# Experts ordered by token count with 128, 64 or 32 slots, and gate and up weights in 8 KB runs

### Which function is being tuned?

```python
def hier_moe(x, wg, bg, we, be, w_gate, w_up, w_down):
    ...
    pg_top, g_sel = lax.top_k(pg, 1)
    ...
    top_v, top_i = lax.top_k(le_sel, TOP_K)
    q = jax.nn.softmax(top_v, axis=-1) * pg_top
    ...
    for g in range(N_GROUPS):
        h = jax.nn.silu(jnp.einsum("btd,edf->btef", x, w_gate[g])) * jnp.einsum("btd,edf->btef", x, w_up[g])
        y = y + jnp.einsum("btef,efd->btd", h * w_full[:, :, g, :, None], w_down[g])
    return y
```

### What was edited?

The experts no longer go in fixed pairs. Experts 0 and 1 come first with 64 slots each; meanwhile VectorE orders the other 30 by token count on chip, and SyncE reads the order before it issues their loads. The two experts with most tokens get 128 slots, the next four 64, the other 24 get 32, in units that mix them. A 128-slot expert uses TensorE undivided, a 32-slot expert four column groups of 32. Scatter is now done for each expert, with as many row groups as it has column groups. Items remain for tokens beyond an expert's slots; they are loaded after the last expert. The rows of gate and up are assigned to partitions so that each partition reads 8 KB in one run; the tokens are written in the matching order of columns. All loops over experts are unrolled. The load of the first layer norm's gain and shift is issued later, and the split of the first weight chunk comes after that of the activations.

```diff
+UNITS = [(64, 2)] + [(32, 4), (128, 1), (32, 4), (64, 2), (32, 4)] * 2
+FIXED = UNITS[0][1]
+RANKED = EXPERTS - FIXED
+FIRST_RANK = {128: 0, 64: 2, 32: 6}
...
+def seats():
+    ranks, out = dict(FIRST_RANK), []
+    for u, (slots, n) in enumerate(UNITS):
+        for lane in range(n):
+            rank = None
+            if u:
+                rank = ranks[slots]
+                ranks[slots] += 1
+            out.append((u, slots, lane, lane == n - 1, rank))
+    return out
...
-        w_gate_v = io["exp_w_gate"].rearrange("l g e (q k p) f -> (l g e) q p k f", p=P, k=KP)
-        w_up_v = io["exp_w_up"].rearrange("l g e (q k p) f -> (l g e) q p k f", p=P, k=KP)
+        w_gate_v = io["exp_w_gate"].rearrange("l g e (q p k) f -> (l g e) q p k f", p=P, k=KP)
+        w_up_v = io["exp_w_up"].rearrange("l g e (q p k) f -> (l g e) q p k f", p=P, k=KP)
...
+            for x, (u, slots, lane, last, rank) in enumerate(SEATS):
+                expert = x
+                if rank is not None:
+                    if x == FIXED:
+                        sp.wait_ge(order_ready, 1)
+                    expert = sp.value_load(order[0:1, rank:rank + 1], min_val=0, max_val=EXPERTS - 1)
+                for j in range(PIECES):
+                    k = PIECES * x + j
+                    s = (k + FIRST_SLOT) % RING
+                    if k < RING - MIX_SLOTS:
                         continue
+                    if k < RING:
+                        if s < RAW:
+                            sp.wait_ge(w_lo_ready, 2 * (len(in_cols) + OUT_CHUNKS - RAW + s) + 2)
+                        else:
+                            sp.wait_ge(w_used, 2 * (len(in_cols) + OUT_CHUNKS))
                     else:
-                        await_piece(g * UNROLL, j - RING)
-                    first, q = 2 * (g * UNROLL + j // PAIR), j % PAIR
-                    if q < 2 * GU_PIECES:
-                        load(s, q % GU_PIECES, first + q // GU_PIECES, False)
-                    else:
-                        load(s, (q - 2 * GU_PIECES) // 2, first + q % 2, True)
-            load_body(0)
-            with sp.Fori(1, LOOPS) as g:
-                load_body(g)
+                        before_x, before_j = (k - RING) // PIECES, (k - RING) % PIECES
+                        if before_j < PIECES - 1:
+                            sp.wait_ge(piece_used, (PIECES - 1) * before_x + before_j + 1)
+                        else:
+                            sp.wait_ge(y_done, copies_before(before_x + 1))
+                    load(s, j, expert)
...
             def load_item(i):
                 expert = sp.value_load(items[0:1, 1, bass.ds(i, 1)], min_val=0, max_val=EXPERTS - 1)
-                for q in range(ITEM_PIECES):
-                    if isinstance(i, int):
-                        await_piece((LOOPS - 1) * UNROLL, BODY - RING + q)
-                    elif q == 0:
-                        sp.wait_ge(i_down, i * 4)
-                    load(q, q % GU_PIECES, expert, q >= GU_PIECES)
+                if isinstance(i, int):
+                    sp.wait_ge(y_done, copies_before(EXPERTS))
+                else:
+                    sp.wait_ge(i_y_done, i * 2)
+                for j, s in enumerate(ITEM_SLOTS):
+                    load(s, j, expert)
...
+            pool.wait_ge(chunk_here[0], 16)
+            pool.dma_start(gain0, io["ln_in_g"].partition_broadcast(P)).then_inc(gain_here[0], 16)
+            pool.dma_start(shift0, io["ln_in_b"].partition_broadcast(P)).then_inc(gain_here[0], 16)
...
-            nc.gpsimd.tensor_tensor(rows[:, TT - 1, :], rows[:, TT - 1, :], shift1, ALU.add).then_inc(h2_ready, 1)
+            nc.gpsimd.tensor_tensor(by_piece_step(tokens[:, TT - 1]), by_piece_row(rows[:, TT - 1]), by_piece_row(shift1), ALU.add).then_inc(h2_ready, 1)
...
+            link(V.scalar_tensor_tensor(out=key, in0=count[:, FIXED:], scalar=64.0, in1=number[0:1, FIXED:], op0=ALU.mult, op1=ALU.subtract))
+            link(V.tensor_tensor(pairs, square_of(key, 1), square_of(key, 2), ALU.is_gt))
+            link(V.tensor_reduce(out=pos, in_=pairs, axis=AX.X, op=ALU.add))
+            link(V.tensor_tensor(pairs, square_of(pos, 1), square_of(number[0:1, 0:RANKED], 2), ALU.is_equal))
+            link(V.tensor_tensor(pairs, pairs, square_of(number[0:1, FIXED:], 1), ALU.mult))
+            V.tensor_reduce(out=order[:, :], in_=pairs, axis=AX.X, op=ALU.max).then_inc(order_ready, 1)
...
+            def spread(t, i, slots, parity, bank):
+                at = slice(i % (P // slots) * slots, (i % (P // slots) + 1) * slots)
+                return mm(psum[:, bank, :], place[at, parity, t * P:(t + 1) * P], y_sb[at, i * slots // P, :], True, True)
+            def scatter(x, t, banks):
+                slots = SEATS[x][1]
+                if t == 0:
+                    pe.wait_ge(place_copied, x + 1)
+                    pe.wait_ge(y_copied, copies_before(x + 1))
+                for i in range(4):
+                    if t == 1 and banks[i] == 4 + i:
+                        pe.wait_ge(added, x * ROUNDS + i + 1)
+                    spread(t, i, slots, x % 2, banks[i]).then_inc(scattered, 1)
+            def gate_up(slot, q, lane, slots, out_):
+                n = P // slots
+                cols = slice(lane * slots, (lane + 1) * slots)
+                for k in range(KP):
+                    kk = q * KP + k
+                    for b in range(n):
+                        of = slice(b * F // n, (b + 1) * F // n)
+                        if n > 1:
+                            ins = mm(out_[b * slots:(b + 1) * slots, 0:2 * F // n], xg[:, kk, cols], gu_slot[slot][:, :, k, of], kk == 0, kk == KD - 1)
+                        else:
+                            for w in range(2):
+                                ins = mm(out_[:, w * F:(w + 1) * F], xg[:, kk, cols], gu_slot[slot][:, w, k, :], kk == 0, kk == KD - 1)
+                return ins
...
+            def down(slot, q, slots, done):
+                n = P // slots
+                for m in range(2 * q, 2 * q + 2):
+                    b, c = m // (4 // n), m % (4 // n)
+                    for i in range(4):
+                        ins = mm(psum[i % n * slots:(i % n + 1) * slots, 4 + i // n, :], hid_t[:, c * P + b * slots:c * P + (b + 1) * slots],
+                                 down_slot[slot][:, m % 2, i * 512:(i + 1) * 512], m == 0, m == 3)
+                        if m == 3 and i % n == n - 1:
+                            ins.then_inc(done, 1)
+                return ins
+            for x, (u, slots, lane, last, _) in enumerate(SEATS):
+                more = last and u + 1 < len(UNITS)
+                def here(j):
+                    k = PIECES * x + j
+                    s = (k + FIRST_SLOT) % RING
+                    pe.wait_ge(arrived[s], 32 * (k // RING + 1))
+                    return s
+                if x == 0:
+                    gather(0, 0)
+                elif lane == 0:
+                    pe.wait_ge(xg_copied, (u + 1) * QUARTERS)
+                for q in range(GU_PIECES):
+                    s = here(q)
+                    if x == 0:
+                        pe.wait_ge(xg_copied, q + 1)
+                    gate_up(s, q, lane, slots, gu_out(x, slots)).then_inc(piece_used, 1)
+                    if x == 0 and q < 2:
+                        for later in ((1, 2), (3,))[q]:
+                            gather(0, later)
+                    if x == 0 and q == 1:
+                        turn_place(0)
+                    if x and q < TT:
+                        scatter(x - 1, q, (4, 5, 6, 7))
+                    if q == 2 and x + 1 < EXPERTS:
+                        pe.wait_ge(place_copied, x + 1)
+                        turn_place(x + 1)
+                if more:
+                    pe.wait_ge(place_copied, x + 2)
+                    gather(u + 1, 0)
+                pe.wait_ge(hid_ready, x + 1)
+                turn_hid(slots).then_inc(hid_turned, 1)
+                if more:
+                    gather(u + 1, 1)
+                pe.wait_ge(hid_copied, x + 1)
+                if x:
+                    pe.wait_ge(added, x * ROUNDS)
+                down(here(GU_PIECES), 0, slots, y_done).then_inc(piece_used, 1)
+                if more:
+                    gather(u + 1, 2)
+                down(here(GU_PIECES + 1), 1, slots, y_done)
+                if more:
+                    gather(u + 1, 3)
```

More of the change, by code:

```diff
@@ L57, with copies, copies_before @@
 KP = KD // GU_PIECES
[L58 to L63, removed]
+PIECES = GU_PIECES + DOWN_PIECES
 QUARTERS = 4
 ROUNDS = 8
-END_BANKS = (3, 0, 2)
-ITEM_BANKS = (3, 0, 1)
-ITEM_PIECES = GU_PIECES + DOWN_PIECES
+FIRST_SLOT = 4
+END_BANKS = (4, 5, 6, 7, 0, 1, 2, 3)
 VEC_COLS = 896
-LAST_SLOT = 6
+LAST_SLOT = 4
+def seats():
[8 more added lines that the diff above has]
+    return out
+SEATS = seats()
+ITEM_SLOTS = [(PIECES * (EXPERTS - 1) + j + FIRST_SLOT) % RING for j in range(PIECES)]
+def copies(slots):
+    return 4 * slots // P
+def copies_before(x):
```

(150 more changed lines are left out.)

382 lines of the change are left out of this document (119 added, 263 removed).

### Where does the old version spend its time?

One profiled execution on the slowest core, in us unless ns is written; L12 is line 12 of the kernel. 1 busy time (PEld: TensorE's weight loads), 2 busy tenths in 40 slices (PEclk: granted clock), 3 DMA queues, 4 the chain that ended last, 5 costly groups with the idle time before them and its releaser, 6 DMA issues.

```text
span 1451.6 us, 17651 instructions
## 1 busy us (share of the span) xinstructions
PE 1317.4 (91%) x7140; PEld 710.2 (49%) x7140; DVE 439.1 (30%) x851; ACT 280.6 (19%) x405; POOL 270.9 (19%) x91
## 2 busy tenths in 40 slices
PE   2899987899499999999999999999999999999994
PEld 1899976899444334344342433424243342434331
DVE  4997897711830111111111111110111111010136
ACT  3334545633201011010110101101010110101011
POOL 5588744588500000000000000000000000000002
PEclk9999998999799999999999999999999999999997
DMA  8365533488479999999999999999999999999992
GB/s 260 93 199 175 174 117 116 145 300 310 174 272 378 406 393 400 400 392 406 387 406 393 400 402 391 406 387 406 395 399 404 389 406 387 406 395 397 404 401 96
DMA packets 210515, 477.75 MB, mean 329 GB/s; under 512 B 7207, under 2 KB 56807, under 8 KB 192423
## 3 DMA queue, kind: packets, MB, share of 16 engines
q1 hardware_dynamic: 208944, 471.89, 87.4%
q0 software_dynamic: 960, 5.03, 1.0%
q10 hardware_dynamic: 567, 0.21, 0.1%
HBM read 475.00 MB, written 2.10 MB: 329 GB/s over the span
## 4 chain that ended last, share of the span: by engine, by line
PE 43%; SPq 38%; DVE 9%; DMA 4%; issue 3%; ACT 2%; POOL 1%; DVEq 0%; ACTq 0%
PE psum L1264 43%; SPq L370 33%; SPq L392 4%; DMA w_raw<-in_w_in 2%; DVE psum L917 2%; DMA ring<-in_exp_w_down 1%; DMA w_raw<-in_w_out 1%; POOL w_lo L505 1%; DVE scratch L912 1%; ACT w_hi L580 1%; DVE act_lo L972 1%; DVE scratch L917 1%; DVE scratch L957 1%; DVE act_lo L868 0%; DVE region L1257 0%
## 5 line engine op out<-in xcount | busy, mean ns | idle before, releaser
L1264 PE MATMUL psum<-ring,turned 128*64 128x512 f32 x2112 | 481.1, 598 | 20.2 <-DMA ring<-in_exp_w_up 17.9
L1264 PEld LDWEIGHTS psum<-ring,turned 128*64 128x64 f32 x2112 | 142.4, 136 | 333.1 <-issue 277.5
L505 POOL TENSOR_TENSOR w_lo<-w_raw,w_hi 128x2048 fp32r<-128x2048 f32 x48 | 223.4, 4661 | 119.1 <-ACT w_hi L580 118.9
L1264 PE MATMUL psum<-ring,scaling 128*64 128x512 f32 x1056 | 237.4, 597 | 8.6 <-DMA ring<-in_exp_w_down 8.1
L1154 DVE TENSOR_TENSOR region<-region,psum 128x512 f32<-128x512 f32 x128 | 88.0, 687 | 497.6 <-PE psum L1264 497.6
L541 POOL TENSOR_TENSOR region<-region,ring 128x1152 f32<-128x1152 f32 x1 | 3.2, 3200 | 1046.7 <-ACT region L807 1046.7
L1264 PEld LDWEIGHTS psum<-turned,rows 128*128 128x128 f32 x1088 | 129.3, 194 | 48.1 <-issue 35.6
L1264 PE MATMUL psum<-scaling,turned 128*128 128x512 f32 x272 | 150.4, 641 | 0.1
L1264 PE MATMUL psum<-turned,rows 128*128 128x128 f32 x1088 | 139.3, 282 | 8.6 <-ACT turned L741 7.3
L1264 PEld LDWEIGHTS psum<-ring,scaling 128*64 128x64 f32 x1056 | 73.5, 137 | 136.8 <-issue 133.5
L580 ACT CAST w_hi<-w_raw 128x2048 fp32r<-128x2048 f32 x48 | 91.3, 1904 | 164.1 <-PE psum L1264 140.2
(11 more groups left out here) (202 smaller groups left out, 744.9 us busy)
## 6 DMA issues: line engine op xcount, KB each, us to landing
ring<-in_exp_w_gate SPq DMA_DIRECT2D x132, 1024.0 KB, 14.2
ring<-in_exp_w_up SPq DMA_DIRECT2D x132, 1024.0 KB, 14.5
ring<-in_exp_w_down SPq DMA_DIRECT2D x132, 1024.0 KB, 17.4
w_raw<-in_w_in SPq DMA_DIRECT2D x16, 2048.0 KB, 9.1
w_raw<-in_w_out SPq DMA_DIRECT2D x8, 2048.0 KB, 8.3
rows<-in_x SPq DMA_DIRECT2D x2, 1024.0 KB, 6.6
scratch<-in_ln_in_g POOLq DMA_DIRECT2D x1, 1024.0 KB, 8.1
scratch<-in_ln_in_b POOLq DMA_DIRECT2D x1, 1024.0 KB, 11.1
```

The source lines that it names most:

```text
L505: nc.gpsimd.tensor_tensor(split_part(w_lo, j), raw_part(j), split_part(w_hi, j), ALU.subtract).then_inc(w_lo_ready, 1)
L1264: return nc.tensor.matmul(dst, lhs, rhs, start=first, stop=last)
```

### What were the times without the change?

| | |
|---|---|
| median of 3 runs | 1455.04 us (1454.85 to 1455.04) |
| the profiled execution, its own time | 1453.72 us |
| its span | 1451.6 us |
| TensorE matmul busy | 1317.4 us (91%) |
| TensorE weight load busy | 710.2 us (49%) |
| VectorE, ScalarE, GpSimd busy | 439.1, 280.6, 270.9 us |
| moved by DMA | 477.75 MB, mean 329 GB/s |
| span in which the experts are computed | about 398 to 1425 us |

### What did the forecast say?

Expert weight transfer was taken as the bound, TensorE close behind. Faster gate and up loads (52 us), no repeat (32) and a shorter tail (2 to 3) sum to about 86 us, a little given back: 1370 us, range 1354 to 1412.

### Did it help?

Faster: a run takes 4.7% less time than it did.

The changed kernel takes 1386.94 us (1386.62 to 1389.36) against 1455.04: a ratio of 0.9532, 95% interval 0.9515 to 0.9548, so 68 us less. The forecast was 1370 us in a range of 1354 to 1412.

What follows compares the result with a forecast made beforehand.

Steps and rivals of the forecast that it cites:

- The faster transfer: Loads of gate and up: 251 MB at 421 instead of 387 GB/s take 596 instead of 649 us, about 52 us less.
- a kernel bound by its transfers from 420 us on: Kernel before, 420 to about 1418 us: expert weight transfer is the bound, DMA engines full at 397 GB/s, TensorE close behind.
- TensorE could not become the bound: Expert matmuls: even if four column groups gain nothing over two, a piece takes 3.65 us against 5.0 us to load.
- The repeat: Second load of an expert with more than 64 tokens: probably goes with 128 slots, 12.6 MB at 397 GB/s, 32 us.
- The tail: After the last expert's loads: it has 32 slots and shorter matmuls, put at 2 to 3 us.
- the ring is full and transfers stand still: Time of ordering the experts and copying tokens with a stride: only a little of the gain is given back.
- the strided token copy: Copy of the tokens before the experts: with ordering the experts, costs only a little, while the ring is full.

### Why was the prediction right in size, and where it missed by 17 us?

**What made the kernel faster.** The changed kernel ends 33 us after its last expert weights, and three things bring these sooner: gate and up come at 421 instead of 387 GB/s (48 to 51 us), no expert is loaded twice (29 us), and the smaller slots keep TensorE short enough not to become the bound itself. No one of them alone gives 68 us. Measured times:

| | gate and up in 2 KB runs | in 8 KB runs |
|---|---|---|
| pairs of 64 slots, with the repeat | 1455.0 us | 1433.2 us |
| pairs of 64 slots, no repeat | 1425.9 us | (not run) |
| ordered, 128, 64 and 32 slots | 1429.7 us | 1386.9 us |
| ordered, count of repeats later | (not run) | 1375.3 us |
| ordered, 64 slots for all, no repeat, count later | (not run) | 1449.2 us |

**The faster transfer was the largest term, and the step held in the changed kernel.** The forecast took 52 us for loading gate and up at the 421 GB/s that the down weights already showed, instead of 387. With the 2 KB runs put back the changed kernel took 42.7 us longer, although, its tokens no longer copied with a stride, its loads went on 8.5 us sooner: 48 to 51 us for the rate. The stretches of gate and up moved 387 GB/s again. The DMA engines are full in both cases (share 1.05 and 1.01), and for nearly the same bytes the page of the profile counts 210515 packets before and 107459 after. The Trainium skill (DMA: Bandwidth & Descriptors, Why small descriptors are slow (HBM only)) gives a fixed overhead of about 3 cycles per packet beside one cycle for each 32 bytes; as an estimate by that page, 67/64 against 259/256 makes 2 KB runs 3.5% slower than 8 KB runs. The trace agrees in direction but shows 421/387, 8.8%. The Trainium skill (DMA: Bandwidth & Descriptors, Specifications) puts the least transfer for line rate at 512 B; here 2 KB was not enough, and the measurement decides.

**The same runs are worth half as much with pairs of 64 slots.** Given to the kernel before alone, they saved 22 us. TensorE then waited for no transfer and needed 60.1 us for a pair, against 59.8 us to load one. The forecast began from a kernel bound by its transfers from 420 us on. The DMA engines were indeed full, but until 742 us TensorE set the pace with the same 60.1 us for a pair, from a ring that was full at the start; it first waited for a weight at 794.9 us, 26.0 us in all, and needed 63.2 us for each of the nine pairs between 802 and 1371 us. Faster loads alone could return no more than that shortage.

What the smaller slots add is not measured by one number. In the new schedule, with no repeat and the late count in both, 64 slots for all experts took 1449.2 us instead of 1375.3: a unit of two experts 62.45 us of TensorE, and again no wait for a transfer. But the old schedule did a pair of 64 slots in 60.1 us. As an estimate, 22 us for the runs and 29.4 us for the repeat, if they add, bring the kernel before to 1404 us; the slots and the new schedule together bring the other 17 us, and 28 us with the late count. No run shows pairs of 64 slots in the old schedule with 8 KB runs and no repeat.

Four column groups do work: a piece of gate and up for 32 slots takes 1.93 us (32 matmuls of 256 columns) at a granted clock of 1.00, the higher of the two levels, and one for 64 slots 3.65 us. The mean for 32 slots over the stage, with the clock lower at times, is 2.3 us.

```profile
471.19 1.93 PE L1324 MATMUL psum<-ring,turned 128*32 128x256 f32 x32 [0.68 <-ACT turned L780]
```

The Trainium skill (TensorEngine Tiling (Array Packing), Key Properties) says that different tiles can load weights and multiply in parallel. The trace agrees: 3.65/1.93 = 1.9 where twice as many groups do half the columns each.

**The step that failed on this point** was the claim that TensorE could not become the bound even if four column groups gained nothing over two, because a piece takes 3.65 us of matmuls and 5.0 us to load. That left out the scatter, the gather, the transposes and the waits between them: with 64 slots for all, the 12 pieces of a unit are 12 x 3.65 = 43.8 us of its 62.45, and loading them takes 59.8. The forecast came out because the column groups did gain; as far as this argument goes, that was luck.

**The repeat.** The forecast put 32 us on not loading one expert twice. The kernel before without its repeat took 1425.9 us, 29.4 us less, with the tokens beyond 64 of one expert left out. Right, up to 3 us.

**The tail.** The forecast took 2 to 3 us from a shorter last expert. The transfers end at about 1418.6 us of 1451.6 before and at 1355.1 of 1387.6 after: 33.0 and 32.5 us. Only 0.5 us is seen.

**The missing 17 us, first part: a pause of VectorE while nothing was in flight, about 12 us.** The forecast charged almost nothing for the new work on VectorE, as "the ring is full and transfers stand still" at that time. Ordering the experts was indeed hidden. But the count of the repeats is another 17 us of VectorE on one partition, it came at the third expert, and TensorE waited 17.5 us for it. A ring of eight pieces had been credited with 40 us of cover. It covers a pause only with what is in flight when the pause begins. Loads had stood still until 410 us, and TensorE was still working through pieces long arrived, so few loads were outstanding; they landed by 491 us, and nothing moved until 503 us. With the count moved to the 17th expert TensorE waited 20.4 us, the DMA engines stayed at 421 GB/s, and the kernel took 1375.3 us, 11.6 less. As its runs lie between 1370.2 and 1375.9 us, this is good to a few us.

**Second part: the strided token copy, about 7 us on the path.** The forecast had it among what is hidden. But during the router no transfer runs (0 GB/s from 380 to 400 us) and the chain goes through VectorE, so each us counts. GpSimd and then VectorE in the changed kernel:

```profile
377.09 7.71 POOL L569 TENSOR_TENSOR scaling<-rows,region 128x2048 f32<-128x2048 f32 x1
384.90 7.37 POOL L572 TENSOR_SCALAR region<-scaling 128x2048 f32<-128x2048 f32 x2
```

```profile
373.17 7.37 DVE L1122 TENSOR_TENSOR scaling<-rows,region 128x2048 f32<-128x2048 f32 x1
...
380.83 3.99 DVE L1128 TENSOR_TENSOR rt<-rt 128x8 f32<-128x8 f32 x1
...
385.06 3.62 DVE L1113 SCALAR_TENSOR_TENSOR rt<-rt 128x4 f32<-128x4 f32 x2
...
388.91 3.37 DVE L1117 TENSOR_TENSOR rt<-rt 128x8 f32<-128x8 f32 x1
```

and with the copy in plain order:

```profile
375.82 6.42 POOL L569 TENSOR_TENSOR scaling<-rows,region 128x2048 f32<-128x2048 f32 x1
382.34 3.75 POOL L572 TENSOR_SCALAR region<-scaling 128x2048 f32<-128x2048 f32 x2
```

```profile
371.89 6.00 DVE L1122 TENSOR_TENSOR scaling<-rows,region 128x2048 f32<-128x2048 f32 x1
...
378.26 4.00 DVE L1128 TENSOR_TENSOR rt<-rt 128x8 f32<-128x8 f32 x1
...
382.50 1.81 DVE L1113 SCALAR_TENSOR_TENSOR rt<-rt 128x4 f32<-128x4 f32 x2
...
384.54 1.57 DVE L1117 TENSOR_TENSOR rt<-rt 128x8 f32<-128x8 f32 x1
```

Operations of VectorE on 8 values take up to 4 us, and the three long ones end at 384.8, 388.7 and 392.3 us; the first and the last are where GpSimd's operations end (384.80 and 392.27). They wait for GpSimd. The Trainium skill (SBUF — State Buffer, SBUF: two separate sides) describes this as an exclusive lock: of a VectorE operation with two SBUF inputs and a GpSimd operation that reads SBUF, the first to start holds the shared ports to its end. The trace agrees: an operation of the same small size with one input, during GpSimd's add, took 0.16 us.

Two things are longer with the stride. GpSimd's two scalings took 7.37 instead of 3.75 us, and that is the 3.6 us more from the logits to the mask (380.39 to 395.89 instead of 377.81 to 389.72). VectorE's own copy took 1.4 us more (7.37 instead of 6.00). GpSimd's add looks longer too, but it ends 4.3 us behind VectorE's copy in both kernels, so its 1.3 us are those of VectorE once more. From the start of the copy to the mask it is 22.7 us with the stride, in four traces, and 17.8 us in the three without.

TensorE pays a second time. It waited 20.3 us for the mask instead of 15.4, and the first gate matmuls that followed ran longer:

```profile
396.17 1.06 PE L1324 MATMUL psum<-mask,before 128*128 128x32 f32 x4 [20.26 <-DVE mask L1143]
...
404.33 5.73 PE L1324 MATMUL psum<-ring,turned 128*64 128x512 f32 x16 [0.77 <-ACT turned L780]
```

and with the copy in plain order:

```profile
390.00 1.06 PE L1324 MATMUL psum<-mask,before 128*128 128x32 f32 x4 [15.35 <-DVE mask L1143]
...
397.92 3.65 PE L1324 MATMUL psum<-ring,turned 128*64 128x512 f32 x16 [0.77 <-ACT turned L780]
```

From 400 to 405 us the first still had a granted clock of 0.50, the lower of the two levels; the second had a mean of 0.82 from 395 to 400 us, so it was back at the higher level for a part of them. The loads go on only when this piece is used up, so these 2.1 us count as well.

**What works the other way.** VectorE's copy began at 373.2 us, 3.3 us sooner than in the kernel before (376.5). It began at 371.9 to 373.6 us in the four traces with the new order of the first loads and splits, and at 376.5 to 378.4 us in the three without. The forecast had no such gain, and no run takes that part of the change alone.

**The sum.** In place of the forecast's 52, 32 and 2 to 3 us with almost nothing given back, the runs show 48 to 51 us for the rate, 29 for the repeat, 0.5 in the tail, 12 lost in the pause, 7 lost by the stride and 3 gained ahead of it: 62 to 65 us. The two profiled executions lie 64.4 us apart (1453.72 and 1389.36), the medians 68. The 51 us for the rate are by the medians and come to 65 of 68 us, the 48 are by the profiled executions and come to 62 of 64.4; the 2 to 3 us left are open. That the median lies only 17 us above the forecast is in part luck: the costs that it took as hidden are 19 us, and each of its three terms came out 1 to 4 us small, against a gain of 3 us that it did not have.

### What carries over to other kernels?

Before crediting a faster transfer, add up what the engine that uses the data waited for it: the 26 us here were about the ceiling for faster loads alone, whatever the bytes divided by the rates say, until the work of that engine shrank too. Full DMA engines don't show that the transfer sets the pace; compare the length of a pair early and late. A prefetch ring hides a pause by what is in flight, not by its size; put long serial work of a side engine where the consumer is already waiting for loads, not just after a stretch in which the ring stood full. Where two engines are within a few per cent of each other, sum all work of the second (scatter, gather, transposes, waits), not only its largest group.

### What did the runs show of the hardware?

- Loads of 1 MB in runs of 2 KB moved 387 GB/s and in runs of 8 KB 421 GB/s, with all 16 DMA engines full in both; the 421 GB/s held for hundreds of us on end.
- GpSimd's two scalings of 128x2048, read with a step of 128 elements on the innermost dimension and written in plain order, took 7.37 us together, and 3.75 us when read in plain order too. VectorE's add of 128x2048, partly beside a GpSimd operation, took 7.37 us written with that step and 6.00 us without.
- A VectorE operation on 8 values with two inputs took up to 4.0 us while GpSimd worked on 128x2048, one with a single input 0.16 us.
- TensorE's granted clock fell to 0.50, the lower of its two levels, in waits of 15 to 20 us. After the wait of 20.2 to 20.3 us in the router the first 16 gate matmuls took 5.73 to 6.14 us in four traces, after one of 15.4 us 3.65 us in three. Where the transfer was the bound and loads were in flight (count of the repeats at the 17th expert) the lower clock cost nothing.
